# A hybrid encoder block on eight cores: the projection weights of the first two heads are loaded at other places of the GpSimd queue

## The edit

The load of the first head's weights moves from the thirteenth GLU unit (`u == 12`) to the ninth (`u == 8`) of GpSimd's loop. The load of the second head's weights moves out of that loop, to behind the load of the pointwise weights `wpw`, which GpSimd issues between the projection units. Nothing else differs.

```diff
@@ -589,9 +589,8 @@
         if u >= 3:
             squares(2 * u - 6)
             squares(2 * u - 5)
-        if u == 12:
+        if u == 8:
             load_wqkv(k, 0)
-            load_wqkv(k, 1)
         if u == 14:
             load_xn(0)
     for e in range(26, 30):
@@ -653,6 +652,7 @@
     load_xn(3)
     po.wait_ge(s["s_conv"], 32)
     po.dma_start(out=k.wpw[:, :, :], in_=k.w_pw2[:, :].rearrange("(k p) n -> p k n", p=128)).then_inc(s["d_wpw"], 16)
+    load_wqkv(k, 1)
     center(2)
     for u in units[8:NB]:
         rope(u)
```

## The computation

```python
q, k, v, glu, gates = jnp.split(jnp.einsum('bsd,de->bse', h, w_in), SPLIT_POINTS, axis=-1)
q, k = apply_rope(q, cos, sin), apply_rope(k, cos, sin)
att = rms_norm(chunk_causal_diff_attention(q, k, v, lam), subln_g) * (1.0 - lam_init)

ga, gb = jnp.split(glu + b_glu, 2, axis=-1)
u = causal_depthwise_conv(ga * sigmoid(gb), dw_kernel, dw_bias)       # width 31
conv = jnp.einsum('bsc,cd->bsd', silu(layer_norm(u, conv_ln_g, conv_ln_b)), w_pw2) + b_pw2

g_att, g_conv = jnp.split(sigmoid(gates + b_gate), 2, axis=-1)
mixed = jnp.einsum('bsd,de->bse', g_att * att + g_conv * conv, w_out)
h = layer_norm(ALPHA * h + mixed, ln1_g, ln1_b)
ff = jnp.square(relu(h @ w_ff1)) @ w_ff2
out = layer_norm(ALPHA * h + ff, ln2_g, ln2_b)
```

## The kernel as it stood

| what | value |
|---|---|
| median of 3 runs (lowest, highest) | 1692.88 us (1689.97, 1696.88) |
| the profiled execution's span (slowest of 8 cores) | 1696.2 us (cores 1685.8 to 1696.2) |
| median core of die 0 and die 1 | 1690.1 us and 1689.4 us |
| TensorE matmuls busy | 1608.3 us (95%) |
| VectorE, ScalarE, GpSimd busy | 925.1, 768.7, 460.1 us |
| chain that ended last: PE, DMA, DVE | 86%, 5%, 3% |
| 180 to 196 us: PE busy, DMA share | 16.00 of 16 us, 0.88 |
| 196 to 212 us: PE busy, DMA share | 16.00 of 16 us, 0.69 |
| 212 to 234 us: PE busy, DMA share | 21.36 of 22 us, 0.68 |
| 234 to 250 us: PE busy, DMA share | 9.24 of 16 us, 0.97 |
| 268 to 276 us: PE busy, DMA share | 0.00 of 8 us, 1.11 |
| 292 to 310 us: PE busy, DMA share | 18.00 of 18 us, 0.12 |

### Profiler output for the unedited kernel

One profiled execution on the slowest core, in us unless ns is written; L12 is line 12 of the kernel. 1 busy time (PEld: TensorE's weight loads), 2 busy tenths in 40 slices (PEclk: granted clock), 3 DMA queues, 4 the chain that ended last, 5 costly groups with the idle time before them and its releaser, 6 DMA issues.

```text
span 1696.2 us, 42670 instructions; the slowest of 8 cores (1685.8 to 1696.2 us)
## 1 busy us (share of the span) xinstructions
PE 1608.3 (95%) x15584; PEld 1021.3 (60%) x15584; DVE 925.1 (55%) x2435; ACT 768.7 (45%) x973; POOL 460.1 (27%) x965
## 2 busy tenths in 40 slices
PE   4899986998999999999999999999999999999997
PEld 2566664466777777777777777766544444444443
DVE  1768364454664756656556565566453572571625
ACT  1112122765666666666666666677430220220210
POOL 2124265633343434334334343321100000000000
PEclk9999998999999999999999999999999999999999
DMA  9764686032424424245234111192546446446441
GB/s 136 131 149 120 120 159 100 10 61 42 68 46 70 89 37 79 46 70 80 45 53 72 21 36 21 24 191 61 196 149 177 178 169 197 174 150 174 176 173 73
DMA packets 154219, 174.70 MB, mean 103 GB/s; under 512 B 120224, under 2 KB 131872, under 8 KB 145184
## 3 DMA queue, kind: packets, MB, share of 16 engines
q1 hardware_dynamic: 131520, 109.34, 24.2%
q0 software_dynamic: 22496, 62.63, 19.8%
HBM read 179.00 MB, written 34.60 MB: 126 GB/s over the span
## 4 chain that ended last, share of the span: by engine, by line
PE 86%; DMA 5%; DVE 3%; issue 3%; ACT 1%; POOL 1%; DVEq 0%; ACTq 0%; SPq 0%; POOLq 0%
PE P L840 15%; PE P L890 13%; PE P L978 13%; PE P L1009 11%; PE P L869 8%; PE P L849 7%; PE P L744 6%; PE P L811 3%; PE P L908 2%; PE P L759 2%; DMA ud<-ust 2%; PE P L998 2%; DMA xh<-xhT 2%; ACT PT L1125 1%; DMA KQ<-kq 1%
## 5 line engine op out<-in xcount | busy, mean ns | idle before, releaser
L1125 ACT ACTIVATE PT<-P 128x1024 bf16<-128x1024 f32 (+1 forms) x576 | 531.0, 974 | 244.3 <-PE P L869 243.0
L890 PE MATMUL P<-VX,PT 128*128 128x129 bf16 x4352 | 309.5, 221 | 11.2 <-DVE PT L1410 5.6
L890 PEld LDWEIGHTS P<-VX,PT 128*128 128x128 bf16 x4352 | 280.5, 98 | 47.8 <-issue 16.3
L840 PE MATMUL P<-wqkv,xo_bf 128*128 128x384 bf16 x1024 | 198.7, 330 | 4.5 <-DVE rb L1404 4.5
L869 PE MATMUL P<-KQ 64*128 64x128 bf16 x4352 | 182.6, 218 | 13.6 <-issue 6.9
L1400 DVE CAST VX<-P 128x128 bf16<-128x128 f32 x224 | 65.1, 291 | 225.7 <-PE P L840 223.4
L612 POOL TENSOR_TENSOR kq<-ra,rb 128x128 bf16<-128x128 f32 (+1 forms) x256 | 111.2, 435 | 255.8 <-DVE rb L1404 240.8
L840 PE MATMUL P<-wqkv,xn 128*128 128x256 bf16 x1024 | 146.2, 280 | 18.2 <-DVE rb L1404 11.4
L869 PEld LDWEIGHTS P<-KQ 64*128 64x128 bf16 x4352 | 128.0, 94 | 50.5 <-issue 18.0
L744 PE MATMUL P<-xo_bf,wgl 128*128 128x512 bf16 x512 | 115.9, 385 | 21.5 <-DMA xo_bf<-xoT 19.9
L840 PEld LDWEIGHTS P<-wqkv,xo_bf 128*128 128x128 bf16 x1024 | 92.2, 98 | 66.4 <-issue 7.6
(11 more groups left out here) (139 smaller groups left out, 2203.1 us busy)
## 6 DMA issues: line engine op xcount, KB each, us to landing
W<-wfb SPq DMA_DIRECT2D x26, 1024.0 KB, 5.6
Wb<-wfb SPq DMA_DIRECT2D x26, 1024.0 KB, 5.0
wfb<-w_ff POOLq DMA_DIRECT2D x16, 1024.0 KB, 8.7
Wc<-wfb SPq DMA_DIRECT2D x12, 1024.0 KB, 4.9
xo<-xown POOLq DMA_DIRECT2D x16, 512.0 KB, 4.2
y<-h POOLq DMA_DIRECT2D x16, 512.0 KB, 4.5
wqkv<-w_qkv POOLq DMA_DIRECT2D x8, 768.0 KB, 8.5
ud<-ust SPq DMA_DIRECT2D x16, 320.0 KB, 4.6
```

The lines of the kernel that those rows point to most:

```text
L840: mm = pe.matmul(P8[:, u.bank, c0:384], block_tokens(k, kk, u.i), k.wqkv[u.h % 2][:, kk, c0:384], start=(kk == 0), stop=(kk == KC - 1))
L890: mm = pe.matmul(P8[:, 4 + b.jj % 2, c * 129:(c + 1) * 129], pt[:, c, i * 128:(i + 1) * 128], k.VX[b.h % 2][:, sl, 0:129], start=(b.first ...
L1125: ac.activation(out=k.PT[b.n % NP][:, :, 0:n], in_=P8[:, 2 * b.buf:2 * b.buf + 2, 0:n], func=AF.Exp, bias=0.0, scale=0.125).then_inc(s["s_ ...
```

## Forecast, written ahead of the run

It took TensorE to bound the kernel where the loads stood (0 us) and the DMA engines where the second load goes (4 us lost): 1692.9 + 4 = 1697 us, range 1690 to 1703 us.

## Measured

Run time stayed within half a per cent, up by 0.44%.

| | before | after |
|---|---|---|
| median of 20 runs | 1694.67 us | 1703.36 us |
| ratio | | 1.0044, interval 1.0028 to 1.0060 |
| the profiled execution's span (cores) | 1696.2 us (1685.8 to 1696.2) | 1694.6 us (1686.2 to 1694.6) |

The kernel became slower by 0.44%, which is 7.5 us of 1692.9 (4.7 to 10.2). The ratio leaves disturbed executions out, which the medians hold. The two profiled executions do not show the verdict in their spans, since the one of after was ahead before the change could act: on the slowest cores GpSimd's squares of the ninth GLU unit began at 130.38 us before and 126.03 us after, and the next loads of tokens were issued at 234.39 and 230.04 us, 4.35 us apart both times. The stage itself is read from the moments within it.

A forecast was written before the change was run, and what follows sets the result against it.

The forecast's parts named there:

- the early load frees nothing: At 180 to 196 us TensorE is busy throughout, so moving the two loads away frees no time: 0 us.
- the transpose is held back by the queue: First KQ transpose, behind the pointwise weights: TensorE restarts 5.5 us later if it ends with the backlog, 1 to 4 if sharing.
- The worth of 768 KB: Added load behind the pointwise weights: some 5.5 us, from about 5.5 MB landing in 40 us between 234.4 and 275 us.
- The sum: Whole kernel: 1692.9 us plus 4 us gives 1697 us, 0.2% slower, within half a per cent.
- nothing gives the delay back: After the wait for the transpose, TensorE is busy throughout (18.00 of 18 us from 292 us), so the delay remains.
- The strongest way to the other side: Transpose unaffected by loads behind the pointwise weights; freed convolution transfers land token loads some 3 us sooner: 1690 us.

## Afterwards

### Why the prediction was right in direction and where its sum was off

**Main cause.** The second head's weights, 768 KB queued behind the pointwise weights, delay the first transpose of `KQ` (the transfer that turns the roped keys and queries of eight projection units), and TensorE waits for it. The transpose lengthened from 17.0 to 21.0 us and TensorE's idle time from 12.2 to 16.2 us, means over eight cores, and the kernel took 1.0044 of the time before. With the same load issued after the first two transposes had landed, and all else as in the change, the ratio was 0.9999 (0.9980 to 1.0018) and the idle time 11.4 us. With 2 MB more behind it the idle time was 36.5 us and the ratio 1.0104.

**That the early load frees nothing: right for the time.** The forecast put this part at 0 us, because TensorE was busy without a gap where the loads had stood. With the first load alone moved the ratio was 1.0015 (0.9992 to 1.0037), and the mean over all cores was 1686.3 us against 1687.3 us before in the same comparison. One detail was missed: before the change three of the eight cores waited 1.0 to 1.5 us for a convolution input in or behind that stretch, and after it none did. It was too little to show.

**That the transpose is held back by the queue: right.** The forecast left open whether the transpose shares the DMA engines with the loads (1 to 4 us lost, for which it gave no rows) or ends only with the queue (all of the added transfer lost), and took 4 us between them. It ends with the queue: in the kernel before it landed 0.7 to 1.0 us behind the pointwise weights on every core, after the change 0.7 to 0.9 us behind the second head's weights. Nothing was won back here by sharing the DMA engines.

**The worth of 768 KB: too large.** It was put at 5.5 us, from the mean rate of the stretch. On the slowest core after the change the second head's weights landed 3.9 us behind the pointwise weights (274.5 and 270.6 us), and 3.4 to 4.6 us behind them over the eight cores. So two terms missed in opposite directions, and the added idle time, 16.2 - 12.2 = 4.0 us, met the 4 us by that accident.

**The sum: low.** 1697 us was forecast, 4 us more; the ratio gives 7.5 us more (4.7 to 10.2), so about 1700 us, inside the range of 1690 to 1703 and within half a per cent in its middle, though the interval reaches over that bound. Part of the difference may lie in the one profiled execution of the kernel before. The time from the issue of the next token loads to the pointwise layer was 57.8 us there, 56.8 and 56.6 us in the two runs that kept the second head's load out of that queue, and 61.2 and 61.6 us in the two that had it there: 4.7 us rather than 4, by the means of these pairs. With the second load alone moved, the mean over all cores was 1692.4 us, against 1687.3 us before in the same comparison, 5.1 us more. What lies between that and the 7.5 us stays open; the interval allows that it is nothing.

**That nothing gives the delay back: right.** From the first matmul of the pointwise layer to the first score matmul it was 58.0 us on nearly all cores in both kernels, and from the pointwise layer to the end 1399.9 us before and 1399.0 us after in the mean.

**The strongest way to the other side did not come.** Freed DMA engines were to let the token loads land 3 us sooner. The convolution's own transfers did become faster (the longest of the stores and reloads between 170 and 240 us fell from 17.0 to 10.5 us on the slowest cores), but the token loads are issued by GpSimd behind work that TensorE paces, at the same distance as before.

### What to carry to other kernels

A load that is needed late should not be queued in front of a short transfer that an engine waits for: find the short transfer in the chain, see which load lands just ahead of it, and count the landing of everything that is already queued when it is issued. The cost here was the added load's own landing time, one for one, though an idle DMA stretch at the old place looks like a gain. The reverse does not hold one for one: a queue shorter by 1 MB took 6.5 us off the wait and gave no time, because the next inputs of TensorE, the pointwise weights and the normalized convolution output, were then late by 3.3 to 5.4 us, and the matmuls behind that wait ran at a lower granted clock (0.58 on average for 8 us on one core).

### What the runs showed of the hardware

The first transpose, on SyncE's queue, was seen complete only when the loads queued on GpSimd's queue ahead of it had landed, 0.6 to 2.8 us behind the last of them on every core of every kernel, from a queue 1 MB shorter than before the change (transpose of 9.6 to 11.6 us) to one 2.75 MB longer (36.8 to 45.4 us); a later transpose of the same size, with the DMA engines at a share below 0.3, took 3.7 us.

Plain transfers on SyncE's queue did not all keep to this, and their place in the order mattered. In the kernel before, a store of the convolution's output was issued about 0.6 us ahead of the two weight loads. It took 8.1 to 18.5 us over the cores and landed between 10 us ahead of the later load and 1.2 us behind it. On core 1, where it landed at 185.0 us, the reload of that output was issued at 185.11 us, behind both loads: it took 11.0 us, to 196.1 us, 0.9 us behind the later load, and 3.8 us on the same core after the change, with no weight load there. But after the change, on core 6, such a reload, issued at 202.72 us behind a 1 MB load of tokens (issued at 198.29 us, landed at 213.5 us), landed at 211.8 us, 1.7 us ahead of that load.

The Trainium skill, in the page "DMA: Bandwidth & Descriptors", section "Queues, rings and completion order", says that each DMA engine takes turns between queues packet by packet; by that alone, I would estimate that a transpose of one `kq` buffer (12 blocks of 128 by 128 bfloat16, 0.4 MB) would be through well before 2 MB of loads, and the trace does not agree (0.7 to 1.0 us behind them). The same section says that the increment of a semaphore lands only after every earlier write of that DMA engine, across its queues; with that the trace agrees for the first transpose in every kernel. Whether the data of the transpose too arrives late, or only its completion, no run here tells apart.

After the idle stretch TensorE's granted clock stood at 0.50 (1.2 GHz) in both kernels, and eight projection matmuls took 1.87 us instead of the 1.03 us of a group of the same shape ahead of that stretch. The longer idle time added nothing to that: from the landing of the transpose to the pointwise layer it was 17.1 us before and after, in the mean.
